# Scan tables, scan inputs and attention rows prepared beside other stages

**Trace summary.** How to read it: one execution, slowest core, us unless ns; L and a number is a source line. 1 busy time by engine, 2 the same in 40 slices (tenths; PEclk the granted TensorE clock), 3 DMA queues, 4 the chain that set the end, 5 groups by cost and what they waited for, 6 DMA issues and landing times. The chain is left out here.

```text
span 4787.8 us, 47160 instructions
## 1 busy us (share of the span) xinstructions
PE 3569.6 (75%) x14828; PEld 2354.0 (49%) x14828; DVE 3111.7 (65%) x4392; ACT 539.2 (11%) x963; POOL 1377.9 (29%) x1097
## 2 busy tenths in 40 slices
PE   4578994155399859849417886766799999999993
PEld 0257881132233357649416765322366666666660
DVE  0737999466687431159987887777766666566665
ACT  0432220122100121112101111000000000000000
POOL 0003440500166203223224342344332222222222
PEclk7778997557699879979758998888899999999996
DMA  8553445300222213242039999999999999899987
GB/s 328 175 166 93 118 151 237 93 9 9 70 103 106 76 44 112 100 147 71 18 155 381 422 422 389 409 394 401 402 397 377 376 376 379 342 375 378 372 326 283
DMA packets 304421, 1147.20 MB, mean 240 GB/s; under 512 B 43513, under 2 KB 116793, under 8 KB 202009
## 3 DMA queue, kind: packets, MB, share of 16 engines
q1 hardware_dynamic: 214170, 532.53, 30.6%
q0 software_dynamic: 81760, 572.78, 29.9%
q10 hardware_dynamic: 8368, 40.34, 2.2%
HBM read 1102.58 MB, written 47.17 MB: 240 GB/s over the span
## 5 line engine op out<-in xcount | busy, mean ns | idle before, releaser
L2562 PE MATMUL peer_ps_y<-peer_v,peer_w 128*128 128x512 f32 x2048 | 908.8, 605 | 223.4 <-DVE peer_w L2632 190.9
L2562 PEld LDWEIGHTS peer_ps_y<-peer_v,peer_w 128*128 128x128 f32 x2048 | 394.7, 194 | 728.2 <-issue 728.2
L2659 DVE SCALAR_TENSOR_TENSOR peer_acc<-peer_ring,peer_weight,peer_acc 128x2048 f32<-128x2048 f32 x256 | 601.4, 2349 | 95.2 <-DVE peer_acc L2642 64.1
L2575 PE MATMUL peer_ps_d<-dense_hT,peer_u 128*128 128x256 f32 x2688 | 583.6, 379 | 0.0
L2575 PEld LDWEIGHTS peer_ps_d<-dense_hT,peer_u 128*128 128x128 f32 x2688 | 510.7, 190 | 78.4 <-issue 10.1
L2383 PE MATMUL dgate_ps_h<-dense_hT,dgate_u 128*128 128x256 f32 x1408 | 332.9, 391 | 58.8 <-DMA dgate_u<-in_peer_u_tiles 58.7
L2542 POOL DMA_INDIRECT peer_ring<-in_peer_v,peer_place x256 | 321.3, 1255 | 125.8 <-POOL peer_place L2538 68.8
L488 PE MATMUL inp_ps<-inp_w,hT 128*128 128x458 f32 x1536 | 323.4, 372 | 23.5 <-POOL inp_w L469 17.6
L2657 DVE CUSTOM_DVE_ANT_0 peer_ring<-peer_ring,peer_h 128x2048 f32<-128x2048 f32 x128 | 293.4, 2292 | 60.0 <-DVE peer_acc L2642 33.8
L2357 DVE CUSTOM_DVE_ANT_0 dgate_ring<-dgate_ring,dgate_h 128x2048 f32<-128x2048 f32 x128 | 289.8, 2284 | 64.6 <-DMA dgate_ring<-in_peer_u,experts 64.4
L2642 DVE TENSOR_TENSOR peer_acc<-peer_acc,peer_ps_y 128x512 f32<-128x512 f32 x256 | 176.0, 688 | 229.7 <-PE peer_ps_y L2562 155.6
(11 more groups left out here) (381 smaller groups left out, 4513.6 us busy)
## 6 DMA issues: line engine op xcount, KB each, us to landing
peer_v<-in_peer_v SPq DMA_DIRECT2D x128, 1024.0 KB, 7.8
ada_w<-in_w_ada SPq DMA_DIRECT2D x48, 2048.0 KB, 14.5
peer_u<-in_peer_u_tiles SPq DMA_DIRECT2D x84, 1024.0 KB, 9.7
dgate_u<-in_peer_u_tiles SPq DMA_DIRECT2D x44, 1024.0 KB, 9.4
ins_raw<-in_w_in SPq DMA_DIRECT2D x64, 458.0 KB, 4.4
inp_raw<-in_w_in SPq DMA_DIRECT2D x64, 458.0 KB, 3.6
outp_raw<-in_w_out SPq DMA_DIRECT2D x32, 512.0 KB, 3.7
route_raw<-in_peer_w_q SPq DMA_DIRECT2D x32, 512.0 KB, 3.5
```

The source lines that it names most:

```text
L2562: last = nc.tensor.matmul(ps_y[q % 2 * DENSE + t][:, :], w[:, e, t * P:(t + 1) * P], v[q][:, e, :], start=(e == 0), stop=(e == FOUR - 1))
L2575: last = nc.tensor.matmul(ps_d[e % 2][:, 0:DT], u[e][:, k, :], hT[:, k, :], start=(k == 0), stop=(k == KD - 1))
L2659: own(V.scalar_tensor_tensor(out=acc[:, t, :], in0=ring[r][:, :], scalar=weight[:, t, bass.ds(i * SHARE + n, 1)], in1=acc[:, t, :], op0=AL ...
```

**Timings so far.**

| | before |
|---|---|
| median of 3 runs | 4787.88 us (4776.82 to 4812.58) |
| the profiled execution's own time | 4789.62 us |
| its span in the profile | 4787.8 us |
| busy TensorE (PE) | 3569.6 us, 75% |
| busy VectorE (DVE) | 3111.7 us, 65% |
| busy GpSimd (POOL) | 1377.9 us, 29% |
| busy ScalarE (ACT) | 539.2 us, 11% |
| granted TensorE clock, mean | 0.868 of full speed |

**Computes.**

```python
m = jax.nn.silu(c) @ w_ada + b_ada          # six parts of 2048 columns
...
dt = jnp.exp(log_dt)[:, None]
mag = jnp.exp(a_re * dt)
ab_re, ab_im = mag * jnp.cos(a_im * dt), mag * jnp.sin(a_im * dt)
...
bb_re = co_re[..., None] * b_re - co_im[..., None] * b_im
...
acc_re, acc_im, hz_re, hz_im = lax.associative_scan(combine, (ar, ai, bu_re, bu_im), axis=1)
...
mix = jnp.concatenate([rms_norm(a, attn_out_g), rms_norm(s, ssm_out_g)], axis=-1) @ w_out
x = x + gate1[:, None, :] * mix
```

**Patch.**

`ssm_prepare` moves into the block of the first conditioning product. Its loads are issued by ScalarE, and TensorE's conditioning steps are filled in between its transposes: 14 steps after the first, 6 before those of C, the rest behind. `turn_rows` of `u` moves into the block of the sample keys' gathers, behind `qk_prepare`. `turn_rows` of the attention rows moves into the block of the sample step, and its programs stand ahead of the later part of TensorE's and ahead of all of VectorE's and ScalarE's in that step. The tables stay in memory from the start on, on its right side; the conditioning piece beside the key choice is halved (KP=1). The output projection's TensorE program waits for the quarters of its input piece by piece.

```diff
@@ -215,10 +215,9 @@
     QUADS = 4
     ROWS = P // QUADS
     W = QUADS * CH
-    KP = 2
-
-    def __init__(self, nc, ctx, a, name, g0, g1, nbuf, cT, m_rows, ones):
-        self.nc, self.cT, self.m_rows, self.ones = nc, cT, m_rows, ones
+
+    def __init__(self, nc, ctx, a, name, g0, g1, nbuf, cT, m_rows, ones, KP=2):
+        self.KP, self.nc, self.cT, self.m_rows, self.ones = KP, nc, cT, m_rows, ones
         self.g0, self.count, self.nbuf = g0, g1 - g0, nbuf
         st = Stage(nc, ctx, name)
         self.w = [st.sb(f"w{b}", [P, self.KP, self.W]) for b in range(nbuf)]
@@ -292,19 +291,25 @@
             act.wait_ge(self.row_stored[b], 16 * self.QUADS * ((self.count - b + 1) // 2))
 
     @classmethod
-    def whole(cls, nc, together, *args):
+    def whole(cls, nc, together, *args, beside=None):
 
         with memory(together) as ctx:
             ada = cls(nc, ctx, *args)
             block = block_of(nc, ctx, together)
 
+            def fill(pe, first, steps):
+                ada.multiply(pe, first, KD * ada.count if steps is None else steps)
+
             @block.sync
             def _(sp):
                 ada.load(sp)
 
-            @block.tensor
-            def _(pe):
-                ada.multiply(pe, 0, KD * ada.count)
+            if beside is None:
+                @block.tensor
+                def _(pe):
+                    fill(pe, 0, None)
+            else:
+                beside(fill)
 
             @block.scalar
             def _(act):
@@ -1318,25 +1323,23 @@
 TURN_3 = 2 * math.pi - TURN_1 - TURN_2
 
 
-def kept_ssm(nc, ctx):
-
-    def sb(name, shape):
-        return ctx.enter_context(nc.sbuf_tensor(name, shape, F32))
-
+def right(nc, ctx, name, shape):
+    return ctx.enter_context(nc.sbuf_tensor(name, shape, F32, side="right"))
+
+
+def kept_tables(nc, ctx):
     return {
-        "uT": sb("uT", [P, SW // P, NT]),
-        "sT": sb("sT", [P, SW // P, NT]),
-        "mag": sb("ssm_mag", [P, ST]),
-        "ab": sb("ssm_ab", [P, 2, ST]),
-        "low": sb("ssm_low", [P, 2, ST, LOW]),
-        "high": sb("ssm_high", [P, 2, ST, HIGH]),
-        "bbT": sb("ssm_bbT", [P, 2, SW // P, P]),
-        "cT": sb("ssm_cT", [P, 3, ST, 2, SSM_CH]),
-        "d": sb("ssm_d", [P, SW // P]),
+        "mag": right(nc, ctx, "ssm_mag", [P, ST]),
+        "ab": right(nc, ctx, "ssm_ab", [P, 2, ST]),
+        "low": right(nc, ctx, "ssm_low", [P, 2, ST, LOW]),
+        "high": right(nc, ctx, "ssm_high", [P, 2, ST, HIGH]),
+        "bbT": right(nc, ctx, "ssm_bbT", [P, 2, SW // P, P]),
+        "cT": right(nc, ctx, "ssm_cT", [P, 3, ST, 2, SSM_CH]),
+        "d": right(nc, ctx, "ssm_d", [P, SW // P]),
     }
 
 
-def ssm_prepare(nc, a, kept, ident, together):
+def ssm_prepare(nc, a, kept, ident, together, fill):
 
     mag, ab, low, high, bbT, cT = (kept[x] for x in ("mag", "ab", "low", "high", "bbT", "cT"))
     POWERS = int(math.log2(SEQ))
@@ -1370,21 +1373,18 @@
         block = block_of(nc, ctx, together)
         DT, MAG_ARG, TH, TH_ABS, DEN, NR, CO_RE, CO_IM, T1, T2, SIN, COS = range(12)
 
-        @block.sync
-        def _(sp):
+        @block.scalar
+        def _(act):
             for j, x in enumerate(("ssm_A_re", "ssm_A_im")):
-                sp.dma_start(rows[:, j, :], a[x].rearrange("(t g) p -> t (g p)", g=2)).then_inc(a_loaded, 16)
-            sp.dma_start(ld[:, :], a["ssm_log_dt"].rearrange("(t g) -> t g", g=2)).then_inc(a_loaded, 16)
+                act.dma_start(rows[:, j, :], a[x].rearrange("(t g) p -> t (g p)", g=2)).then_inc(a_loaded, 16)
+            act.dma_start(ld[:, :], a["ssm_log_dt"].rearrange("(t g) -> t g", g=2)).then_inc(a_loaded, 16)
             for j, x in enumerate(("ssm_B_re", "ssm_B_im")):
-                sp.dma_start(b_in[:, j, :, :], a[x].rearrange("(t g) p c -> (g p) t c", g=2)).then_inc(b_loaded, 16)
+                act.dma_start(b_in[:, j, :, :], a[x].rearrange("(t g) p c -> (g p) t c", g=2)).then_inc(b_loaded, 16)
             for j, x in enumerate(("ssm_C_re", "ssm_C_im")):
                 for e in range(2):
-                    sp.dma_start(c_in[:, j, :, e, :], a[x].rearrange("(k g) c p -> (g c) k p", k=SW // P)).then_inc(c_loaded, 16)
-            sp.dma_start(kept["d"][:, :], a["ssm_D"].rearrange("(k g) c -> (g c) k", k=SW // P),
+                    act.dma_start(c_in[:, j, :, e, :], a[x].rearrange("(k g) c p -> (g c) k p", k=SW // P)).then_inc(c_loaded, 16)
+            act.dma_start(kept["d"][:, :], a["ssm_D"].rearrange("(k g) c -> (g c) k", k=SW // P),
                          allow_slow_non_contiguous=True).then_inc(c_loaded, 16)
-
-        @block.scalar
-        def _(act):
             act.wait_ge(dve_asks, 1)
             nc.scalar.activation(w[:, DT, :], col[:, 2, :], ACT.Exp).then_inc(act_did, 1)
             act.wait_ge(dve_asks, 2)
@@ -1502,6 +1502,7 @@
             for j in range(3):
                 last = nc.tensor.transpose(ps_a[:, j * ST:(j + 1) * ST], rows[:, j, :], ident[0:ST, 0:ST])
             last.then_inc(cols_turned, 1)
+            fill(pe, 0, 14)
             pe.wait_ge(bb_ready, 1)
             for m in range(4):
                 j, q = divmod(m, 2)
@@ -1509,6 +1510,7 @@
                     k = 4 * q + n
                     last = nc.tensor.transpose(ps_b[m][:, n, :], bb[:, j, 4 * k:4 * k + 4, :, :].rearrange("p t g c -> p (t g c)"), ident[:, :])
                 last.then_inc(b_turned, 1)
+            fill(pe, 14, 6)
             pe.wait_ge(c_loaded, 80)
             for m in range(4):
                 pe.wait_ge(b_copied, m + 1)
@@ -1516,6 +1518,7 @@
                 for n in range(4):
                     last = nc.tensor.transpose(ps_b[m][:, n, :], c_in[:, j, 4 * q + n, :, :].rearrange("p e s -> p (e s)"), ident[:, :])
                 last.then_inc(c_turned, 1)
+            fill(pe, 20, None)
 
 
 
@@ -1673,10 +1676,10 @@
             ada.stored(act)
 
 
-def ssm_sample(nc, a, kept, hn, ident):
+def ssm_sample(nc, a, kept, hn, ident, together, beside):
 
     uT, sT, ab, bbT, cT = (kept[x] for x in ("uT", "sT", "ab", "bbT", "cT"))
-    with ExitStack() as ctx:
+    with memory(together) as ctx:
         st = Stage(nc, ctx, "sstep")
         h0 = st.sb("h0", [NB, 2, ST * P])
         h0T = st.sb("h0T", [P, 2, ST, NB])
@@ -1695,7 +1698,7 @@
         y_summed = st.sem("y_summed")
         y_ready = st.sem("y_ready")
         s_ready = st.sem("s_ready")
-        block = ctx.enter_context(nc.Block())
+        block = block_of(nc, ctx, together)
 
         @block.sync
         def _(sp):
@@ -1716,6 +1719,11 @@
                     last = nc.tensor.matmul(ps_u[:, q, c:c + NB], bbT[32 * q:32 * q + 32, e, k, :], uT[32 * q:32 * q + 32, k, SEQ:NT],
                                             start=True, stop=True)
             last.then_inc(input_ready, 1)
+
+        beside()
+
+        @block.tensor
+        def _(pe):
             pe.wait_ge(h_ready, 1)
             for j in range(ST):
                 k, q = divmod(j, 4)
@@ -1971,10 +1979,10 @@
         @block.tensor
         def _(pe):
             pe.sem_inc(w_used, NSPLIT)
-            pe.wait_ge(mix_ready, 4)
             with pe.Fori(0, CHUNKS) as c:
                 for m in range(PIECES):
                     b = m % NSPLIT
+                    pe.wait_ge(mix_ready, m * KP // Q + 1)
                     pe.wait_ge(w_ready, c * PIECES + (m + NRAW + 1))
                     pe.sem_inc(turn, 1)
                     for t, (t0, n) in enumerate(TILES):
@@ -2845,7 +2853,11 @@
         constants(nc, ident, ones)
         cT = whole.enter_context(nc.sbuf_tensor("conditioning_T", [P, KD, Conditioning.ROWS], F32))
         silu_turned(nc, a, cT, ident)
-        Conditioning.whole(nc, None, a, "ada1", 0, 2, 4, cT, m_rows, ones)
+        ssm = whole.enter_context(ExitStack())
+        tables = kept_tables(nc, ssm)
+        with Together(nc) as both:
+            Conditioning.whole(nc, both, a, "ada1", 0, 2, 4, cT, m_rows, ones,
+                               beside=lambda fill: ssm_prepare(nc, a, tables, ident, both, fill))
 
         def modulation(ctx):
 
@@ -2861,9 +2873,10 @@
                 def beside():
                     project_rows(nc, "inp", hT, a["w_in"], proj, IN_COLS // 8, TILES[:NP_TILES], both, sets=1)
 
-                    Conditioning.whole(nc, both, a, "ada4", 2, 4, 3, cT, m_rows, ones)
+                    Conditioning.whole(nc, both, a, "ada4", 2, 4, 3, cT, m_rows, ones, 1)
 
                 sample_select(nc, score_rows, pos_rows, both, beside)
+        tables["uT"] = right(nc, ssm, "uT", [P, SW // P, NT])
         with ExitStack() as ctx:
             kept = kept_attention(nc, ctx)
             chosen = kept_choice(nc, ctx)
@@ -2871,23 +2884,23 @@
                 new_stored = nc.alloc_semaphore("new_rows_stored")
                 rows = sample_gather(nc, a, chosen, new_rows, pos_rows, new_stored, ident, both)
                 qk_prepare(nc, a, proj, kept, {"prompt": flat_p, "sample": flat_s}, ident, both, new_rows, new_stored, rows)
```

(26 more changed lines are left out.)

**Outcome.** The edit saved 0.98% of the run time.

The changed kernel took 4748.02 us (median of 5 runs, 4743.84 to 4755.5) against 4787.88 us (5 runs, 4776.82 to 4812.58). By the medians that is 39.9 us or 0.8% less. The ratio on record, taken over the runs and not as the quotient of the two medians, is 0.9902 with a 95% interval of 0.9876 to 0.9927, so 1.0% less. The profiled execution of the changed kernel took 4755.5 us and its span is 4753.7 us, 34.1 us less than that of before. In the profile's page of the changed kernel the work is nearly the same as before (VectorE 3111.3 us busy against 3111.7, TensorE 3590.6 against 3569.6); its place has moved.

A forecast was written before the change was run, and what follows sets the result against it. The prediction took three stretches to be touched, each held by something else, such as VectorE's dependent chain before the scan. Its terms, -65 + 8 - 8 - 2 = -67 us, gave 4721 us, with a range of 4697 to 4758.

The forecast's parts named there:

- The stage in front of the scan: Between sample attention and scan, filled by VectorE's dependent chain: the whole stage leaves the path, -65 us.
- The tables beside the first conditioning product: At the first conditioning product, where TensorE waits for weights: small reads share the DMA engines with the weight stream, +8 us.
- That the chain fits: Beside the first conditioning product: VectorE's chain of some 64 us fits, as the product runs for about 92 us.
- The forecast's way to a slower kernel: First conditioning product: small reads double its 92 us and hold the tables back too, 4805 us; slower by over 1%: 0.03.
- The scan's inputs beside the gathers: At the gathers, where TensorE stands idle for 33 us: turning the inputs takes about 20, so 0.
- The attention rows beside the sample step: Turning took 31.5 us; in the sample step, behind the input products, about +23 comes back: -8 net.
- The output projection's earlier start: At the output projection: it may start on its first quarter of input, about -2 us.

**Why the prediction was right, and which of its terms was not.**

The time forecast was 4721 us with a range of 4697 to 4758; 4748.02 lies in it, near its upper end. The gain forecast was 67 us and 40 came (34 in the profiled execution). "Faster by over 1%" had a chance of 0.85; it came out just on the other side of that line, at 0.8% by the medians and 1.0% by the ratio on record. The path was foreseen, and one term of the sum was too small by 25 us. That the time still lies in the range is owed to the range's width, 37 us above the sum, and not to that term. Point by point:

- The stage in front of the scan, 65.3 us, would leave the path. It did: from the last store of the sample attention to the scan's first load 68.3 us became 3.0.
- The tables beside the first conditioning product would cost 8 us, as a share of the DMA engines' traffic, because a chain of some 64 us fits into a product of 92. This is the step that failed: it cost 33.2 us. The 8 us were an estimate that no row gave, put on shared traffic alone, and the chain was taken to start at once. The runs split the 33.2. Sharing the engines took 3.4 us at most: with the tables' inputs B and C read in 2 KB rows (the same bytes, which then reach the tables in another order) the stage was over at 105.45 us against 102.01 in the kernel before, and with the whole product ahead of the tables the product itself ended only 3.4 us later. The other 29.8 us come from the short runs of B and C (64 and 256 bytes), which beside weight packets of 7.7 KB get about one packet for each of those: 2467 against 2570 between 10 and 60 us. With B and C in long rows these 29.8 us were gone. Of them, 11.0 went when ScalarE's activations were put ahead of the loads whose issue holds it for 55.9 us, and by difference 18.8 are B's late landing, 61.4 us after issue where it took 5.1 in the kernel before, with no weight stream beside it. That the chain fits was right: with the loads ahead of the weights it was done at 84.1 us, and TensorE did not wait for it.
- The forecast's way to a slower kernel, that the small reads double the conditioning and hold the tables back, had its second half right. The weights were hardly slowed while they ran: the matmuls on the first seven pieces began within 32.0 us (17.98 to 50.02) instead of 31.4 (17.27 to 48.63). The tables were late, and TensorE's wait for them, 36.5 us, stopped the weights. With the whole product put ahead of that wait the weights never stopped, the tables came later still, and the stage ended 25.0 us later than in the changed kernel (4778.27 us in all).
- The scan's inputs beside the gathers would cost nothing. They were turned by 976.12 us, 16.0 us after their first load where about 20 was forecast, and the gathers went on to 985.57.
- The attention rows beside the sample step would give 31.5 and take about 23 back, because TensorE comes to them behind the input products and the sample step waits behind them. Measured: 32.3 given, 21.5 taken, and from the first transpose of these rows at 1622.60 to VectorE's first work on the sample states at 1643.79 it is 21.2.
- The output projection's earlier start would give 2; its first matmul came 2.6 us sooner after its first load.
- Differences of the other stretches, 11.4 us together (2.1, 1.6, 2.0 and 5.7), were not in the sum. The first of them holds the scan's inputs and the halved conditioning piece: up to the gathers' first load it is 4.9 us longer, from there on 2.8 shorter. Each is read from one execution of each kernel, and the five runs of the changed kernel differ by 11.7 us, so no cause is given for them.

The main cause of the measured outcome: the change takes a stage of 65 us off the path, and gives half of it back in the first stage, 33.2 us, since the tables' short reads wait for their turns beside the weight stream. With those loads issued ahead of the weights on SP's queue and nothing else changed the kernel took 4727.68 us beside 4797.45 us of the kernel before, a ratio of 0.986, against 0.9902 for the change as it was; the two intervals overlap by a little, but the runs do not (4725.82 to 4740.11 us against 4743.84 to 4755.5), and the stage itself was 20.3 us shorter in the traces.

**What to carry to other kernels.**

Before small loads are put beside a large stream, count their packets, not their bytes: beside a stream of long rows on another queue a load of thousands of short runs advances by about one run for each row of the stream. Give such a load long rows where the layout allows it (here they put the numbers in another order), or issue it on the stream's own queue ahead of the stream. Here the stage was then 3.4 and 12.9 us longer than without the tables, instead of 33.2. And put nothing that starts a chain behind an issue that may stand: the work behind the issue in that engine's program waits as well.

**What the runs showed of the hardware that was not expected.**

Two queues took turns by packets though the packets differed in size by a factor of about 100: 2467 packets of about 73 bytes against 2570 of 7.7 KB between 10 and 60 us of the changed kernel, and 788 against 788 between 60 and 75 us where TensorE did the whole product first. One DMA issue held ScalarE's queue for 55.9 us, and for 61.3 us where the weights went on; with 128 rows it took 0.66, and on SP's queue ahead of the weights 2.33. The first half of B, with as many runs, was issued in 0.83 us or less, so the queue takes some thousands of short runs and then makes its engine wait. How many can be estimated: when the issue of the second half ended, the queue had moved 2861 packets in the changed kernel, 3136 where the weights went on, and 2995 on SP's queue ahead of the weights. So of B's 8192 runs some 5,000 to 5,400 were still waiting then, with or without the weights beside them (an estimate: the counts hold a few packets of other loads). Where exactly the wait begins was not measured.
